# One wait in the weight-load queue of a mixture-of-experts encoder step: the last two down weights are asked for one gather later

## The chip, the cores and the metric

The kernel runs on one core of one Trainium2 chip. The metric is the time of one launch on the device in microseconds (us), and of several runs the median is given. The engines are TensorE (PE in the profile; PEld is its weight load), VectorE (DVE), ScalarE (ACT), GpSimd (POOL) and SyncE (SP). SP and POOL here mostly issue transfers, which the core's 16 DMA engines carry out.

## The reference: a streaming encoder layer with 16 experts

The layer takes 512 prompt rows and 64 sample rows of width 1024. It normalizes them, projects them, runs a pooling mixer beside a differential attention, projects back, and then adds a mixture of experts. Only the expert part matters here:

```python
h2 = rmsnorm(x, g_ffn)
# one of 4 groups by argmax, the 2 best of its 4 experts, softmax weights times the group's probability
for e in range(N_EXPERTS):                                  # 16
    he = jax.nn.silu(h2 @ w_gate[e]) * (h2 @ w_up[e])       # 1024 -> 256
    moe = moe + combine[..., e:e + 1] * (he @ w_down[e])    # 256 -> 1024
x = x + moe
y = rmsnorm(x, g_final)
```

Each row goes through two experts. All data is float32.

## The kernel before

The front half (projections, pooling, attention, output projection, router) is not touched. The expert part runs the 16 experts one after another, at positions i = 0 to 15; `expert_at(i)` says which expert stands at a position. "The fifteenth expert" is position 14, and the last two are positions 14 and 15. Each expert takes at most 128 rows in a tile of 128.

**Weights.** Each position needs three blocks of 1 MB: gate, up and down. They live in a ring of four slots: slot 0 is `ring0`, slots 1 and 2 lie in `region_a`, slot 3 in `region_w`. So position 14 is in `region_a` and position 15 in `region_w`. All weight loads are issued by SP, in program order. The loop `for i in range(E - RING)` runs i = 0 to 11. It waits for the gate and up products of position i, asks for gate and up of position i + 4 (`load_gate_up`), then waits for the down product of position i - 1 (`down_done`) and for the rows of position i + 2 (`xg_loaded`, lines 563 and 564), and asks for the down block of position i + 3 (`load_down`). After the loop, lines 569 and 570 wait for the down product of position 11 and ask for the down block of position 15. SP has nothing else to issue after that. The three blocks of one slot count up one semaphore, `ring_loaded[slot]`.

**Rows.** POOL gathers the normalized rows of each position from `h2_rows` (`h_rows` in the profile) into one of two tiles `xg` in `region_x` (`gather_h2`, helper line 707, semaphores `xg_loaded[0]` for even positions and `xg_loaded[1]` for odd ones). It also gathers the running sums from `summed_rows` into `xacc`, which lies in `mix` (`gather_acc`, line 707), stores the sums back (`store_acc`, line 712) and stores finished rows (`store_out`, line 712, twice per position). All of these go through one queue, q0 in the profile; the weight loads of SP go through q1.

**The order on PE,** written out by hand in `expert`: for position i it waits for the transposed rows (`xT_act`) and for all three weight blocks (`ring_loaded`, line 1311), runs gate and up (line 1224, 64 matmuls; line 1232 for position 15), waits for the rows of position i + 1 (line 1320) and transposes them (line 1217, 8), and runs the down product of position i - 1 (lines 1264, 1265, 1269). In position 14 it also runs the down product of 14 itself.

**ACT** (loop from line 1669): sum of squares of position i - 2, silu of position i (line 1660), copy of the transposed rows of i + 1 with the gain (`rows_out`, line 1639), and `wd_his(i + 1)`, a rounded copy of the next down block (line 1653). In i = 13 it makes the copy of both block 14 and block 15, and both wait for `ring_loaded` of their slot (line 1643). **DVE** makes the remainder of the same blocks (`wd_los`, line 2229), the product of silu and up (`he_out`, lines 2214 to 2216), and adds the weighted down product to the sums (`add_rows`, line 2239), once the gather of the sums has landed.

The line in question, on SP, and the wait on PE that the block answers to:

```python
if i >= 1:
    sp.wait_ge(down_done, 2 * i)                                  # line 563
    sp.wait_ge(xg_loaded[i % 2], 16 * ((i + 2) // 2 + 1))         # line 564
    load_down((i - 1) % RING, expert_at(i - 1 + RING))            # line 565
...
pe.wait_ge(ring_loaded[u], it * 48 + 48)                          # line 1311
```

Of the kernel before, what the change touches and what calls it, by code (L numbers as in the profile page):

```python
# [54 lines left out]
E = G * EPG  # L55
# [6 lines left out]
RING = 4  # L62
# [22 lines left out]
def expert_at(i):  # L85

    return i % G * EPG + i // G


def build(nc, x_prompt, x_sample, cache_k, cache_v, state_pool, g_mix, w_in, w_pool, pool_scale,  # L90
# [4 lines left out]
    with ctx:  # L95
# [12 lines left out]
        def sems(name, n):  # L108
            return [sem(f"{name}{i}") for i in range(n)]
# [292 lines left out]
        xg_loaded = sems("xg_loaded", 2)  # L402
# [56 lines left out]
        def _(sp):  # L459
# [15 lines left out]
            def load_gate_up(slot, e, signal=None):  # L475
                load_gate(slot, e, signal)
                load_up(slot, e, signal)
# [9 lines left out]
            def load_down(slot, e, signal=None):  # L487
                signal = signal or ring_loaded[slot]
                sp.dma_start(wd_sb[slot], wd_v[DS(e, 1)].rearrange("a p c n -> (a p) c n")).then_inc(signal, 16)
# [69 lines left out]
            for i in range(E - RING):  # L559
                sp.wait_ge(up_full, i + 1)  # L560
                load_gate_up(i % RING, expert_at(i + RING))
                if i >= 1:
                    sp.wait_ge(down_done, 2 * i)
                    sp.wait_ge(xg_loaded[i % 2], 16 * ((i + 2) // 2 + 1))
                    load_down((i - 1) % RING, expert_at(i - 1 + RING))
                if i == 2:
                    sp.wait_ge(routed, 1)
                    sp.dma_start(gfin, g_final.rearrange("(a d) -> a d", a=1).to_broadcast([P, D])).then_inc(gains_loaded, 16)
# [1843 lines left out]
```

## Time and profile before

| | |
|---|---|
| median of 3 runs | 433.28 us (432.04 to 435.11) |
| the profiled execution's own time | 431.96 us |
| its span, first to last instruction | 430.1 us |
| PE busy | 410.4 us (95%) |
| q1 (weight loads and other loads of SP) | 71.97 MB, 45.0% of the DMA engines' span |
| q0 (gathers and stores of POOL) | 18.93 MB, 12.3% |

Durations below come from the one profiled execution, whose time stands 1.32 us under the median. Times such as 381.96 are microseconds from the start of the span. "us to landing" is the time from the issue of a transfer to the arrival of its last part.

### The profile page before, as it was taken

To read this page: it belongs to the slowest core of one execution; us is meant where nothing else is said; L and a number is where in the kernel's file an instruction comes from. 1 tells how busy PE (TensorE), PEld (TensorE's weight loads), DVE (VectorE), ACT (ScalarE), POOL (GpSimd) and SP (SyncE) were. 2 spreads that over 40 slices of the span, in tenths; PEclk is the share of its full clock that TensorE was granted. 3 is DMA by queue.
4 is the path that set the end of the run, shared out by engine and by line. 5 is a ranking of instruction groups with operands and counts; after the bars stand their busy time and mean duration, and the time that the engine had idled before them with its cause. 6 is when DMAs were issued, how large, how long until landed. Compare 5 with 4: busy or idle time off the path is not lost.

```text
span 430.1 us, 7798 instructions
## 1 busy us (share of the span) xinstructions
PE 410.4 (95%) x2922; PEld 358.8 (83%) x2923; DVE 274.6 (64%) x663; ACT 197.6 (46%) x486; POOL 127.1 (30%) x210
## 2 busy tenths in 40 slices
PE   7899999999999999999998899999999999998992
PEld 3687999997876886787885899999999999988991
DVE  3846430805759898636456898655557777756984
ACT  6476230705565766332222734444545555544623
POOL 2012000200034325261001313333335555554443
PEclk9999999999999999999999999999999999999997
DMA  8851704406000039923225689999999999987221
GB/s 274 312 175 50 233 2 142 164 2 203 2 1 3 0 130 420 392 109 149 98 99 194 193 333 421 340 400 375 360 348 346 380 329 365 349 320 248 98 87 51
DMA packets 32074, 91.37 MB, mean 212 GB/s; under 512 B 11200, under 2 KB 11712, under 8 KB 27942
## 3 DMA queue, kind: packets, MB, share of 16 engines
q1 hardware_dynamic: 20790, 71.97, 45.0%
q0 software_dynamic: 11248, 18.93, 12.3%
q8 instruction: 21, 0.34, 0.4%
q14 instruction: 15, 0.12, 0.1%
HBM read 86.38 MB, written 26.01 MB: 261 GB/s over the span
## 4 chain that ended last, share of the span: by engine, by line
PE 79%; DMA 6%; DVE 6%; ACT 4%; issue 3%; POOL 0%; SPq 0%; DVEq 0%; ACTq 0%; POOLq 0%
PE ps L1224 22%; PE ps L834 10%; PE ps L836 9%; PE ps L835 9%; DMA region_x<-h_rows,lists 5%; PE ps L1264 3%; PE ps L1265 3%; PE ps L1269 3%; PE ps L1217 3%; PE ps L998 2%; PE ps L963 2%; PE ps L1232 2%; DMA region_w<-in_w_in 1%; PE ps L981 1%; PE ps L1034 1%
## 5 line engine op out<-in xcount | busy, mean ns | idle before, releaser
L1224 PEld LDWEIGHTS ps<-region_p,region_a 128*128 128x128 f32 x512 | 58.3, 192 | 1.0 <-DVE region_p L2105 0.4
L1224 PE MATMUL ps<-region_p,region_a 128*128 128x128 f32 x512 | 58.5, 276 | 0.0
L836 PE MATMUL ps<-region_a_r,region_w_r 128*128 128x288 f32 x192 | 56.6, 295 | 0.0
L834 PE MATMUL ps<-region_a_r,ring_r 128*128 128x288 f32 x128 | 40.6, 317 | 0.0
L835 PE MATMUL ps<-region_a_r,ring_r 128*128 128x288 f32 x128 | 37.8, 295 | 0.0
L836 PEld LDWEIGHTS ps<-region_a_r,region_w_r 128*128 128x128 f32 x192 | 36.1, 188 | 0.0
L1639 ACT ACTIVATE region_p<-ps,gffn_sb 128x128 f32<-128x128 f32 x116 | 31.6, 383 | 8.5 <-PE ps L1217 8.5
L834 PEld LDWEIGHTS ps<-region_a_r,ring_r 128*128 128x128 f32 x128 | 24.1, 188 | 6.8 <-issue 3.3
L1224 PEld LDWEIGHTS ps<-region_p,ring 128*128 128x128 f32 x256 | 29.1, 192 | 0.8 <-DVE region_p L2127 0.5
L707 POOL DMA_INDIRECT region_x<-h_rows,lists x13 | 16.7, 1282 | 44.3 <-DVE slot_w L2208 44.3
L1224 PE MATMUL ps<-region_p,ring 128*128 128x128 f32 x256 | 29.3, 276 | 0.4 <-DVE region_p L2127 0.4
L1660 ACT ACTIVATE region_t<-ps 128x256 f32<-128x256 f32 x15 | 5.7, 381 | 51.4 <-PE ps L1224 51.4
L2239 DVE SCALAR_TENSOR_TENSOR mix<-ps,slot_w,mix 128x1024 f32<-128x1024 f32 x15 | 19.2, 1282 | 14.0 <-DMA mix<-summed_rows,lists 7.1
L1835 DVE TENSOR_SCALAR region_q<-ps 128x288 f32<-128x288 f32 x8 | 3.7, 458 | 33.9 <-PE ps L836 33.9
L835 PE MATMUL ps<-region_w_r,mix_r 128*128 128x512 f32 x64 | 25.1, 392 | 0.0
L2214 DVE TENSOR_TENSOR region_t_r<-region_t,ps 128x256 fp32r<-128x256 f32 x15 | 6.3, 419 | 29.4 <-ACT region_t L1660 29.4
L1264 PE MATMUL ps<-region_q_r,region_t_r 128*128 128x512 f32 x60 | 24.7, 411 | 0.0
L835 PEld LDWEIGHTS ps<-region_a_r,ring_r 128*128 128x128 f32 x128 | 24.1, 188 | 0.0
L1500 ACT ACTIVATE region_p<-ps,negm 128x128 f32<-128x128 f32 (+4 forms) x40 | 20.7, 527 | 5.8 <-DVE negm L1867 5.8
L712 POOL DMA_INDIRECT summed_rows<-mix,lists x12 | 17.4, 1452 | 16.5 <-DVE mix L2239 15.0
L1224 PEld LDWEIGHTS ps<-region_p,region_w 128*128 128x128 f32 x192 | 21.9, 192 | 0.2
L712 POOL DMA_INDIRECT out_y_prompt<-region_x,lists x12 | 12.1, 1004 | 33.5 <-DVE region_x L2255 29.9
(381 smaller groups left out, 1033.6 us busy)
## 6 DMA issues: line engine op xcount, KB each, us to landing
region_a<-in_w_gate SPq DMA_DIRECT2D x8, 1024.0 KB, 9.6
region_a<-in_w_up SPq DMA_DIRECT2D x8, 1024.0 KB, 18.7
region_a<-in_w_down SPq DMA_DIRECT2D x8, 1024.0 KB, 18.9
region_w<-in_w_in SPq DMA_DIRECT2D x2, 2048.0 KB, 10.0
region_w<-in_w_out SPq DMA_DIRECT2D x2, 2048.0 KB, 7.9
ring<-in_w_gate SPq DMA_DIRECT2D x4, 1024.0 KB, 8.7
ring<-in_w_up SPq DMA_DIRECT2D x4, 1024.0 KB, 18.3
ring<-in_w_down SPq DMA_DIRECT2D x4, 1024.0 KB, 13.3
```

The source lines that it names most:

```text
L707: pool.indirect_dma_start(out=dst, out_offset=None, in_=src, in_offset=bass.IndirectOffsetOnAxis(ap=at, axis=0), bounds_check=bound[n], oo ...
L712: pool.indirect_dma_start(out=dst, out_offset=bass.IndirectOffsetOnAxis(ap=at, axis=0), in_=src, in_offset=None, bounds_check=bound[n], oo ...
L834: pe.matmul(out, lhs_hi, rhs_hi, start=first, stop=False)
L835: pe.matmul(out, lhs_hi, rhs_lo, start=False, stop=False)
L836: return pe.matmul(out, lhs_lo, rhs_hi, start=False, stop=last)
L1217: ins = pe.transpose(ps[:, k // 4, (k % 4) * P:(k % 4 + 1) * P], src[:, k, :], ident[:, :])
L1224: ins = pe.matmul(ps[:, 2 + b, (first + c) * P:(first + c + 1) * P], w[:, k, c * P:(c + 1) * P], xT[:, b, k, :], start=(k == 0), stop=(k = ...
L1264: pe.matmul(ps[:, bank + half, :], he_hi[:, b, c, :], w_hi[:, c, n], start=(c == 0), stop=False)
L1265: pe.matmul(ps[:, bank + half, :], he_hi[:, b, c, :], wd_lo[u][:, c, n], start=False, stop=False)
L1500: ins = act.activation(prob[0:m, n % 2, c, 0:w], ps[0:m, 2 * (n % 2) + c, 0:w], ACT.Exp, bias=negm[0:m, n % 2, c:c + 1], scale=-1.0, accum ...
L1639: return act.activation(xT[:, b, k, :], ps[:, k // 4, (k % 4) * P:(k % 4 + 1) * P], ACT.Copy, scale=gffn_sb[:, k:k + 1])
L2239: dve.scalar_tensor_tensor(acc, ps[:, bank:bank + 2, :], slot_w[:, w:w + 1], acc, ALU.mult, ALU.add).then_inc(added, 1)
```

## The change

```diff
                 sp.wait_ge(up_full, i + 1)
                 load_gate_up(i % RING, expert_at(i + RING))
                 if i >= 1:
+                    n = i + 3 if i == E - RING - 1 else i + 2
                     sp.wait_ge(down_done, 2 * i)
-                    sp.wait_ge(xg_loaded[i % 2], 16 * ((i + 2) // 2 + 1))
+                    sp.wait_ge(xg_loaded[n % 2], 16 * (n // 2 + 1))
                     load_down((i - 1) % RING, expert_at(i - 1 + RING))
```

For i = 1 to 10 the wait is the same as before. In the last turn, i = 11, SP waited for the rows of position 13 ahead of the request for down block 14; now it waits for the rows of position 14. The request for down block 15 follows in the same queue, behind the same wait. No instruction is added or taken away.

## Rows read from the trace of the kernel before

**Rows 1.** The page: PE and VectorE busy, the queues, the chain by engine

```profile
PE 410.4 (95%) x2922; PEld 358.8 (83%) x2923; DVE 274.6 (64%) x663; ACT 197.6 (46%) x486; POOL 127.1 (30%) x210
PE 79%; DMA 6%; DVE 6%; ACT 4%; issue 3%; POOL 0%; SPq 0%; DVEq 0%; ACTq 0%; POOLq 0%
```

**Rows 2.** Timeline of PE, 382 to 412: start, duration, instruction, [idle before <- releaser]

```profile
381.95 1.09 PE L1217 MATMUL ps<-ident,region_x 128*128 128x128 f32 x8 [0.50 <-DMA region_x<-h_rows,lists]
...
385.84 7.31 PE L1224 MATMUL ps<-region_p,region_a 128*128 128x128 f32 x64
...
394.32 1.09 PE L1217 MATMUL ps<-ident,region_x 128*128 128x128 f32 x8 [1.17 <-DMA region_x<-h_rows,lists]
...
398.01 7.31 PE L1224 MATMUL ps<-region_p,region_a 128*128 128x128 f32 x64
...
408.77 0.39 PE L1264 MATMUL ps<-region_q_r,region_t_r 128*128 128x512 f32 x1
...
411.49 7.31 PE L1232 MATMUL ps<-region_p,region_w 128*128 128x128 f32 x64
```

**Rows 3.** Timeline of SP's issues, the last of them

```profile
370.87 0.60 SPq L485 DMA_DIRECT2D region_w<-in_w_up  x1
381.96 0.38 SPq L489 DMA_DIRECT2D region_a<-in_w_down  x1
386.03 0.38 SPq L489 DMA_DIRECT2D region_w<-in_w_down  x1
```

**Rows 4.** Timeline of POOL: the gathers of rows 14 and 15

```profile
372.61 1.34 POOL L707 DMA_INDIRECT region_x<-h_rows,lists  x1 [1.36 <-DVE slot_w L2208]
...
384.49 1.01 POOL L707 DMA_INDIRECT region_x<-h_rows,lists  x1 [0.56 <-DVE slot_w L2208]
```

**Rows 5.** DMA issues of single stretches at 370 to 386: last number is us to landing

```profile
region_w<-in_w_up SPq DMA_DIRECT2D x1, 1024.0 KB, 18.1
region_a<-in_w_down SPq DMA_DIRECT2D x1, 1024.0 KB, 11.8
region_w<-in_w_down SPq DMA_DIRECT2D x1, 1024.0 KB, 11.2
region_x<-h_rows,lists POOLq DMA_INDIRECT x1, 21.7
region_x<-h_rows,lists POOLq DMA_INDIRECT x1, 16.1
```

**Rows 6.** DMA queues 389 to 394.3: packets, MB, share of 16 engines

```profile
q1 hardware_dynamic: 268, 1.03, 47.6%
q0 software_dynamic: 327, 0.44, 22.5%
```

**Rows 7.** The same view, 394.3 to 397.3

```profile
q0 software_dynamic: 320, 0.44, 42.5%
q1 hardware_dynamic: 29, 0.09, 7.7%
```

**Rows 8.** DMA issues at 229 to 236 and 239 to 248: two earlier down blocks

```profile
ring<-in_w_down SPq DMA_DIRECT2D x1, 1024.0 KB, 4.8
region_a<-in_w_down SPq DMA_DIRECT2D x1, 1024.0 KB, 7.8
```

**Rows 9.** Timeline of ACT, 395 to 406

```profile
395.45 2.17 ACT L1639 ACTIVATE region_p<-ps,gffn_sb 128x128 f32<-128x128 f32 x8 [0.82 <-PE ps L1217]
398.27 1.99 ACT L1653 CAST region_q_r<-region_a 128x1024 fp32r<-128x1024 f32 x2 [0.65 <-PE ps L1269]
400.17 1.99 ACT L1653 CAST ring_r<-region_w 128x1024 fp32r<-128x1024 f32 x2
402.06 1.05 ACT L1666 ACTIVATE region_q<-mix 128x1024 f32<-128x1024 f32 x1
...
405.36 0.39 ACT L1660 ACTIVATE region_t<-ps 128x256 f32<-128x256 f32 x1 [2.15 <-PE ps L1224]
```

**Rows 10.** Timeline of VectorE, 391 to 407

```profile
391.89 1.28 DVE L2239 SCALAR_TENSOR_TENSOR mix<-ps,slot_w,mix 128x1024 f32<-128x1024 f32 x1 [3.40 <-DMA mix<-summed_rows,lists]
...
402.92 2.35 DVE L2229 TENSOR_TENSOR region_w_r<-region_w,ring_r 128x1024 fp32r<-128x1024 f32 x2
405.77 0.42 DVE L2214 TENSOR_TENSOR region_t_r<-region_t,ps 128x256 fp32r<-128x256 f32 x1 [0.49 <-ACT region_t L1660]
```

## The prediction, made before the changed kernel was run

> **What bounds the kernel now.** I read the page first. PE is busy for 410.4 of the 430.1 us and carries 79% of the chain that ended last [rows 1]. A change in the loads can only matter where PE stands waiting for a transfer, so I looked next at PE's timeline around the edit, and then at what the transfers in flight there cost each other.
>
> The edit acts once, in the last turn of SP's loop. At that place PE waits twice for rows: 0.50 us before the transposes of rows 13 and 1.17 us before those of rows 14, which start at 394.32 [rows 2]. From 394.32 PE runs without a gap of its own through the transposes, the down product of position 12, gate and up of position 14 (from 398.01) and gate and up of position 15 (from 411.49) [rows 2]. The reader should see the small size of what can be won: if rows 14 were there when gate and up of position 13 end, at 385.84 + 7.31 = 393.15, PE would start 1.17 us sooner, and no more. The 0.50 us before rows 13 cannot be won, because that wait ends at 381.95, before the first moved request (381.96) [rows 2, 3].
>
> Next the transfers. Rows 14 are asked for at 372.61 and take 21.7 us, so they land at about 394.3 [rows 4, 5]. Down block 14 is asked for at 381.96 and lands 11.8 us later, at 393.8. Block 15 is asked for at 386.03 and lands 11.2 us later, at 397.2 [rows 3, 5]. The up block 15, asked for at 370.87, lands at 370.87 + 18.1 = 389.0 [rows 3, 5].
>
> **The change, part by part.** It adds and removes no instruction, so the sum has no busy time in it, only shifts.
>
> *What moves.* Request 14 moves from 381.96 to the landing of rows 14, call it R. Request 15 moves from 386.03 to R + 0.4 (one issue takes 0.38 us [rows 3]); its own wait, for the down product of 11, was over at 386.03. Nothing else is queued behind these on SP: its loop is over, and what follows waits for the end of the kernel. POOL's queue is not moved past anything and keeps its order.
>
> *Who waits for the moved blocks.* PE before gate and up of position 14 (block 14) and of 15 (block 15), since one semaphore counts all three blocks of a slot. ACT in its rounded copies, at 398.27 and 400.17 [rows 9]. DVE behind ACT, at 402.92 for block 15 [rows 10].
>
> *How early R becomes.* No row shows rows 14 without the two down blocks, so I bound R. The late bound is today's 394.3: the gather may be held by its own queue. The early bound is 389.0: up block 15 is in flight until then and is not moved, and the slowest of the engines serve it next to the gather. Between 389.0 and 394.3 q1 carries nothing but down blocks and takes 47.6% of the engines, while q0 takes 22.5% [rows 6]. If the engines that end last split their time about evenly between q0 and q1, q0 needs half of those 5.3 us alone, so R = 389.0 + 2.6 = 391.6. That is my value, an estimate. It is before 393.15, so PE's 1.17 us would go.
>
> The Trainium skill, DMA: Bandwidth & Descriptors, "Queues, rings and completion order", says that a DMA engine takes turns between the queues that have work on it, a packet at a time. By that rule the even split, and with it R near 391.6, would hold; a gather held by its own queue alone would contradict it.
>
> *How long block 14 takes from R.* The two nearest rows of a 1 MB down block on engines that were not full are 4.8 us (nothing else in flight at issue) and 7.8 us (gathers and stores of POOL beside it) [rows 8]. The busy end is 11.8 us [rows 5], with an up block queued ahead and a second down block behind. At R the up block is gone, but q0 is not idle: between 394.3 and 397.3 it still holds 42.5% of the engines against 7.7% for q1 [rows 7], and rows 15 are on their way from 384.49 for 16.1 us, to 400.6 [rows 4, 5]. That is nearer to the first two rows than to the third. I take a little under the middle of 4.8 and 7.8, 5.9 us. Block 14 then lands at 391.6 + 5.9 = 397.5.
>
> *The sum on PE.* With rows 14 in time, PE is ready for gate and up of 14 at 398.01 - 1.17 = 396.84. The copy of the transposed rows moves along with the transposes (it ends at 395.45 + 2.17 = 397.62 today [rows 9], so at 396.45). Block 14 at 397.5 is now what ends last: PE starts at 397.5 in place of 398.0, which is a gain of 0.5 us. The sum by its terms: -1.17 (the wait for rows 14 is gone), +0.66 (the new wait for block 14). Against the profiled execution: 431.96 - 0.5 = 431.5; against the median 433.28 - 0.5 = 432.8 us.
>
> *The cover of block 15.* It would land at about 2 to 4 us after block 14, so near 400 to 401. ACT takes it after block 14's copy, then needs 1.99 us for its own copy and about 1.2 for a sum of squares before silu of position 14, which starts at 405.36 [rows 9]. So a landing up to about 402 costs ACT nothing. Beyond that silu and the product behind it slide, and the down product of 14 needs them at 408.77 [rows 2]; from silu to that product it took 405.36 to 405.77 + 0.42 = 0.83 us [rows 9, 10]. So block 15 may land up to 408.77 - 0.83 - 1.2 - 1.99 = 404.7 before PE stands. Gate and up of 15 need it at 411.49, and also the copy of rows 15 behind silu, which leaves a similar margin. I put this part at nothing. The cover is 404.7 - 401 = 3.7 us thick; behind it each us costs one.
>
> *The sums.* The gather of the running sums holds DVE up to 391.89 [rows 10]. It stands in the same queue ahead of rows 14 and can only land sooner. DVE's work there is not what PE waits for, so nothing is counted.
>
> **The rivals.**
>
> *A. Full gain.* Block 14 lands by 396.84, which needs R + 4.8 <= 396.84, R at most 392.0. PE starts 1.17 us sooner: 432.1 us. For it: the DMA engines are half idle after 391. Against it: q0's backlog [rows 7].
>
> *B. Early gather, late block cancel exactly,* or the gather was held elsewhere and the block is in time: no change, 433.3 us. That the new wait never blocks is excluded, since rows 14 land at 394.3 and SP gets past the other wait before 381.96.
>
> *C. The gather is not freed (slower).* The place is the wait of PE for slot 2 before gate and up of position 14. If R stays at 394.3, because the gather is held by its own queue of stores and gathers, block 14 lands at 394.3 + 5.9 = 400.2 and PE starts 2.2 us late: 435.5 us. With 4.8 and 7.8 us it is +1.1 to +4.1, so 434.4 to 437.4. It decides from R + landing > 398.01 on. For it: q0 stays busy after q1 has nearly emptied [rows 7], so the gather's own queue is long. Against it: q1 took twice q0's share just before rows 14 landed [rows 6].
>
> *D. The block is as slow as today.* 391.6 + 11.8 = 403.4, 5.4 us late: 438.7 us. For it only the rows of the busy stretch [rows 5]; against it that q1 then holds these two blocks and nothing more. The Trainium skill, DMA: Bandwidth & Descriptors, "Rules for kernel authors", says to issue a transfer early and wait for it late, so that its fixed cost lies under other work; it speaks against this change, and C and D are what it would look like here.
>
> *E. Block 15 late on ACT.* From its request at 392.0 it would have to take over 12.7 us to pass 404.7, more than the 11.2 and 11.8 us of the busy rows [rows 5]. At 14 us it would be 1.3 us past the margin: 434.6 us.
>
> **How the numbers follow.** Two measurements of this kernel can be told apart from about 1% on, 4.3 us. Forecast 0.44 (own range 432.1 to 434.7: R = 391.6 with 4.8 to 7.8 us gives -1.17 to +1.4), A 0.17, B 0.10, C 0.18, D 0.06, E 0.02, and 0.03 for a gain over 1% by something that I don't see, as no wait in reach is that long. C ends between 434.4 and 437.4; I count 0.05 of it, and D, as slower by over 1%: 0.11. Faster by over 1%: 0.03. Within 1%: 0.86. The likeliest time is 432.8. The range goes from 431.6 (A, less half a us for the spread of the runs) to 436.4, which takes in C with up to 6.8 us of landing and E, and leaves out D and the end of C.
>
> **What the profile after would show.** Request 14 on SP starts at R, with request 15 0.4 us behind; R between 391 and 393 confirms the first step, R near 394.3 is C. The transposes of rows 14 on PE show no wait and start 1.17 us closer to the end of gate and up of 13. Gate and up of 14 show a short new wait, for block 14, of 0 to 1 us; over 2 us is C or D, and the landing time of the block tells which. The silu of 14 should follow gate and up of 14 at once, as now; if the copies at line 1653 stand right before it, E has happened. The prediction is wrong if the down blocks land over 8 us after their request or if the gather does not move.

## The result, and the profile after

The changed kernel takes 436.1 us (median of 22 runs, 432.39 to 440.37) against 433.19 us before (22 runs, 431.83 to 436.75). The ratio is 1.0061, with a 95% interval of 1.0042 to 1.0080: slower by 2.6 us, 1.8 to 3.5. It compares fast runs alone: three slow ones of the changed kernel (439.39 to 440.37 us) are left out of it, and with them in the medians stand 2.9 us apart. The profiled execution took 434.94 us, with a span of 433.2 us against 430.1.

Timeline of SP after the change. It answers to [rows 3]; the two requests moved from 382 and 386 to 391.

```profile
371.58 0.48 SPq L485 DMA_DIRECT2D region_w<-in_w_up  x1
391.14 0.38 SPq L489 DMA_DIRECT2D region_a<-in_w_down  x1
391.56 0.47 SPq L489 DMA_DIRECT2D region_w<-in_w_down  x1
```

DMA issues of the stretches 372 to 374 and 391 to 392 after the change, last number us to landing. They answer to [rows 5].

```profile
region_x<-h_rows,lists POOLq DMA_INDIRECT x1, 17.8
...
region_a<-in_w_down SPq DMA_DIRECT2D x1, 1024.0 KB, 8.1
region_w<-in_w_down SPq DMA_DIRECT2D x1, 1024.0 KB, 12.2
```

Rows 14 (asked for at 373.32) land at 391.1 after 17.8 us, where it was 21.7 before. Block 14 lands 8.1 us after its request, at about 399.3, and block 15 at 403.8.

Timeline of PE after the change. It answers to [rows 2] (every line number is one higher than before).

```profile
386.21 7.30 PE L1225 MATMUL ps<-region_p,region_a 128*128 128x128 f32 x64
393.36 1.04 PE L1218 MATMUL ps<-ident,region_x 128*128 128x128 f32 x8
...
399.40 9.01 PE L1225 MATMUL ps<-region_p,region_a 128*128 128x128 f32 x64 [2.27 <-DMA region_a<-in_w_down]
408.24 1.04 PE L1218 MATMUL ps<-ident,region_x 128*128 128x128 f32 x8
...
414.59 7.30 PE L1233 MATMUL ps<-region_p,region_w 128*128 128x128 f32 x64
```

Three things are to be seen. The wait of 1.17 us for rows 14 is gone (no bracket at 393.36). A wait of 2.27 us for block 14 has come in its place, at 399.40. And the 64 matmuls of gate and up of 14 take 9.01 us, where the same 64 take 7.30 at 386.21. The busy time by stretches, with the granted clock as the eighth number of a row (after the five engines' busy times), shows why (1.00 is full speed):

```profile
core 0: us, PE busy (x) PEld busy (x) DVE busy (x) ACT busy (x) POOL busy (x), PEclk, DMA share, GB/s
399.40:400.50 1.10, 1.10 (x10) 1.10 (x11) 0.14 (x1) 1.10 (x2) 0.80 (x2) 1.00 0.47 179
400.50:403.90 3.40, 3.40 (x19) 3.40 (x18) 2.22 (x2) 0.85 (x2) 1.69 (x2) 0.50 0.32 94
403.90:408.00 4.10, 4.10 (x38) 4.10 (x38) 2.36 (x2) 2.97 (x4) 0.00 (x0) 1.00 0.15 54
```

From 400.5 to 403.9 PE ran at the lower level, 1.2 GHz in place of 2.4, and did 19 matmuls in 3.4 us. The fall came 1.1 us after PE had started again from its wait.

The two profiles add up by stages on PE. From the start of gate and up of 13 to that of 14 it was 398.01 - 385.84 = 12.17 us [rows 2] and is 399.40 - 386.21 = 13.19: +1.02. From there to gate and up of 15 it was 411.49 - 398.01 = 13.48 and is 414.59 - 399.40 = 15.19: +1.71, the clock. From there to the end it is 18.6 in both. With 0.37 us that this execution had lost before gate and up of 13, the sum is 3.10 us, the 433.2 - 430.1 of the spans.

### The profile page after: what moved, and what is told of

The parts are those of the page before. It is cut to its first block, busy times and chain, and to the rows that moved or that the text cites. A ratio compares the mean times of both kernels' runs of the same rounds, so it can differ in the third digit from the quotient of the medians.

```text
span 433.2 us, 7799 instructions
## 1 busy us (share of the span) xinstructions
PE 412.9 (95%) x2923; PEld 360.5 (83%) x2923; DVE 274.9 (63%) x663; ACT 197.8 (46%) x486; POOL 125.2 (29%) x210
## 3 DMA queue, kind: packets, MB, share of 16 engines
q0 software_dynamic: 11248, 18.93, 12.2%
## 4 chain that ended last, share of the span: by engine, by line
PE 78%; DMA 7%; DVE 6%; ACT 4%; issue 3%; POOL 0%; SPq 0%; DVEq 0%; ACTq 0%; POOLq 0%
PE ps L1225 22%; PE ps L835 10%; PE ps L837 9%; PE ps L836 9%; DMA region_x<-h_rows,lists 4%; PE ps L1265 3%; PE ps L1266 3%; PE ps L1270 3%; PE ps L1218 2%; PE ps L999 2%; DMA region_a<-in_w_down 2%; PE ps L964 2%; PE ps L1233 2%; DMA region_x<-in_x_prompt 1%; PE ps L982 1%
## 5 line engine op out<-in xcount | busy, mean ns | idle before, releaser
L1225 PEld LDWEIGHTS ps<-region_p,region_a 128*128 128x128 f32 x512 | 59.9, 196 | 3.5 <-issue 2.7
L1225 PE MATMUL ps<-region_p,region_a 128*128 128x128 f32 x512 | 60.2, 280 | 2.3 <-DMA region_a<-in_w_down 2.3
L1225 PE MATMUL ps<-region_p,region_w 128*128 128x128 f32 x192 | 22.0, 275 | 0.0
## 6 DMA issues: line engine op xcount, KB each, us to landing
region_a<-in_w_down SPq DMA_DIRECT2D x8, 1024.0 KB, 17.8
ring<-in_w_down SPq DMA_DIRECT2D x4, 1024.0 KB, 12.2
```

Of the source, the lines that this page charges most:

```text
L1225: ins = pe.matmul(ps[:, 2 + b, (first + c) * P:(first + c + 1) * P], w[:, k, c * P:(c + 1) * P], xT[:, b, k, :], start=(k == 0), stop=(k = ...
```

## The experiments

The theory at the start, theory 1: the loss is PE's new wait for block 14 plus the lower clock behind it; the block is late because it shares the engines with what GpSimd has in q0. Rivals were that holding the requests back hurts by itself, by idle DMA engines and late blocks (theory 2); that block 15, asked for right behind, slows block 14 (theory 3); and that the clock fell by chance or for another cause. Ratios are to the kernel before, run on the same chip.

**Only block 15 held back.**

```diff
# against the kernel before
             sp.wait_ge(down_done, 2 * (E - RING))
+            sp.wait_ge(xg_loaded[0], 16 * ((E - 2) // 2 + 1))
             load_down(RING - 1, expert_at(E - 1))
```

> The kernel before, with one wait added: the request for down block 15 also waits for the rows of position 14; block 14 is asked for at its old place, behind the rows of position 13. Theory 1 (the loss of the changed kernel is PE's new wait for block 14 and the lower clock behind it): block 14 lands near 393.8 as before, PE has no wait for it, the granted clock stays at full speed up to the last product, and the time is at or slightly under the one before, ratio 0.997 to 1.000. Theory 2 (holding requests back leaves the DMA engines idle and makes everything behind them late, block 15 included): block 15 lands past 404, ACT stands before silu of 14, ratio 1.004 or more.

432.72 us, ratio 0.9975 (0.9948 to 1.0001). PE of this kernel:

```profile
386.92 7.30 PE L1225 MATMUL ps<-region_p,region_a 128*128 128x128 f32 x64
395.66 1.09 PE L1218 MATMUL ps<-ident,region_x 128*128 128x128 f32 x8 [1.43 <-DMA region_x<-h_rows,lists]
399.34 7.30 PE L1225 MATMUL ps<-region_p,region_a 128*128 128x128 f32 x64
```

Rows 14 come no sooner: PE still stands 1.43 us for them, 8.7 us after the start of gate and up of 13 (8.5 before, 4.9 in the changed kernel). So block 14 in flight is enough to hold them; it landed at 395.5 itself, 0.2 us ahead of the rows. Block 15, asked for at 395.68, lands 7.8 us later, and PE does not wait for it. Holding this request back does not hurt by itself.

**Block 15 behind block 14.**

```diff
# against the changed kernel
             sp.wait_ge(down_done, 2 * (E - RING))
+            sp.wait_ge(ring_loaded[RING - 2], 48 * (E // RING))
             load_down(RING - 1, expert_at(E - 1))
```

> The changed kernel, but down block 15 is asked for only once block 14 has landed. Theory 3 (block 14 took 8.1 us because block 15, asked for 0.4 us behind it, shares the engines): block 14 lands about 6 us after its request, PE's wait of 2.3 us shrinks under 0.5 us, the clock stays up, ratio about 0.998. Theory 1 (the 8.1 us come from the start of the transfer and from the gathers and stores of POOL): block 14 still takes about 8 us, the wait and the lower clock stay, and block 15 lands 6 to 8 us after block 14, at about 406, which adds a wait of 1 to 3 us at silu of 14: ratio 1.006 to 1.012.

435.82 us, ratio 1.0064 (1.0037 to 1.0092). DMA issues at 391 and at 399.8, and PE:

```profile
region_a<-in_w_down SPq DMA_DIRECT2D x1, 1024.0 KB, 8.1
region_w<-in_w_down SPq DMA_DIRECT2D x1, 1024.0 KB, 5.2
```

```profile
399.84 9.01 PE L1226 MATMUL ps<-region_p,region_a 128*128 128x128 f32 x64 [2.52 <-DMA region_a<-in_w_down]
```

Alone in q1, block 14 takes the same 8.1 us. Theory 3 has fallen. Theory 1 had expected one more wait from block 15; that missed, since block 15 took only 5.2 us. In the last 1.3 us before block 14 landed the 16 engines were busy for only 6% of the time. So its last parts came late on a few engines while most were free, and a mean share of the engines does not show how long a block will take.

**Down blocks with semaphores of their own.**

```diff
# against the changed kernel
+        tail_down = w_v_loaded[0:2]
-            load_down(...)                          # blocks 14 and 15
+            load_down(..., tail_down[0 or 1])
-                pe.wait_ge(ring_loaded[u], it * 48 + 48)
+                pe.wait_ge(ring_loaded[u], it * 48 + (32 if left in (0, 1) else 48))
+                act.wait_ge(tail_down[i - (E - 2)], 32)   # in wd_his of 14 and 15
```

> The changed kernel, but down blocks 14 and 15 count semaphores of their own, which ACT waits for; PE starts gate and up of 14 and 15 as soon as those two blocks of the slot are there. Requests stay where the change put them. Theory 1: PE's wait of 2.3 us and the lower clock behind it are gone, PE runs through from the transposes of 14, with perhaps 0.3 us before the down product of 14: ratio 0.997 to 1.000, 1.2 us of gain at most. Theory 2: the late blocks are needed by ACT and VectorE anyway, so the wait only moves to the down product of 14 or to gate and up of 15, and the ratio stays at 1.004 or more.

432.65 us, ratio 1.0004 (0.9974 to 1.0034). The loss is gone, in PE's wait and in the clock (at full speed up to the end of PE's work), but no gain is left either. VectorE and then PE of this kernel:

```profile
400.08 2.36 DVE L2234 TENSOR_TENSOR region_a_r<-region_a,region_q_r 128x1024 fp32r<-128x1024 f32 x2 [1.01 <-ACT region_q_r L1658]
404.70 2.36 DVE L2234 TENSOR_TENSOR region_w_r<-region_w,ring_r 128x1024 fp32r<-128x1024 f32 x2 [2.25 <-ACT ring_r L1658]
```

```profile
396.68 7.30 PE L1226 MATMUL ps<-region_p,region_a 128*128 128x128 f32 x64
...
410.34 7.30 PE L1234 MATMUL ps<-region_p,region_w 128*128 128x128 f32 x64
420.62 0.50 PE L1245 MATMUL ps<-ring_r,region_t_r 128*128 128x512 f32 x1 [1.60 <-DVE region_t_r L2227]
```

PE reaches gate and up of 15 1.15 us sooner than before (410.34 against 411.49), and then stands 1.60 us for VectorE, which had stood 3.3 us for the two late blocks. Both expectations are half right here: PE's wait was the loss, and the late blocks eat the gain on VectorE.

**The same semaphores on the kernel before,** as a control.

> The kernel before with nothing but the semaphores of their own for down blocks 14 and 15; the requests stay at 382 and 386. PE does not wait for either block in the kernel before, so theory 1 says no change: ratio 0.999 to 1.001, rows 14 landing about 21.7 us after their request. Rival (the wait for the slot's third block held PE without the profile showing it, and part of what own semaphores did for the changed kernel was this): ratio 0.997 or less.

433.73 us, ratio 1.0000 (0.9973 to 1.0027); rows 14 took 21.9 us. The semaphores alone do nothing.

**Block 15's work on ACT and VectorE one position later.**

```diff
# against the kernel with own semaphores; in wd_his on ACT and in wd_los on VectorE
-                    if i == E - 3:
+                    if i == E - 2:
```

> The kernel with semaphores of their own for down blocks 14 and 15, and ACT's rounded copy and VectorE's remainder of block 15 made one position later (behind silu and the rows of 15, and behind the sum of position 13). In the run before it block 15 landed at 403.6, VectorE stood 2.25 us for it and PE then stood 1.60 us before the last down product. Theory 1: with block 15 off the way of silu of 14, the last product waits no longer, PE keeps its 1.15 us, the ratio is 0.996 to 0.998. Rival: VectorE's row of work is full from 396 to the end whatever its order, so the last product waits as long as in the run before: ratio about 1.000.

433.8 us, ratio 1.0024 (0.9996 to 1.0053). The last product still waits 1.40 us for VectorE. The rival holds: VectorE stood 1.63 us for the copy of block 14 and 1.38 us for silu instead, and its timeline shows no further gap in which to make that up before the last product.

**PE kept running in the wait.**

```diff
# against the changed kernel, in expert()
+                if left == 1:
+                    pe.wait_ge(idx_ready, E + EARLY + 1)
+                    keep_running(10, 7)
                 pe.wait_ge(xT_act, i + 1)
                 pe.wait_ge(ring_loaded[u], it * 48 + 48)
```

> The changed kernel with 10 more matmuls of a constant tile (into a free bank, results not used) between the down product of 12 and the wait for block 14: about 2.3 us of PE work in place of PE's 2.3 us of idle time. Theory 1: the wait itself costs 0.5 us beside before and the clock fall behind it 1.7 us; with PE kept running the clock stays at its higher level, gate and up of 14 take 7.3 us in place of 9.0, ratio 1.000 to 1.002. Rival (the clock falls there by chance or because of the DMA load, not because PE stood): the clock falls as in the changed kernel, ratio 1.006.

434.63 us, ratio 1.0023 (0.9996 to 1.0050).

```profile
398.24 2.33 PE L901 MATMUL ps<-ones 128*128 128x512 bf16 x10
401.25 7.38 PE L1225 MATMUL ps<-region_p,region_a 128*128 128x128 f32 x64 [0.68 <-DMA region_a<-in_w_down]
```

Gate and up of 14 start as late as in the changed kernel (8.27 us after the request for block 14, against 8.26), but take 7.38 us in place of 9.01. In this profile the clock stays at full speed through the wait and up to the end of PE's work. Of the 2.6 us of loss over the runs, 1.0 is left (-0.2 to 2.2), in line with the +1.02 of the wait, though the two kernels' intervals overlap a little. (In its own profile the stage from the start of gate and up of 13 to that of 14 is 1.60 us longer than before, because rows 14 landed 0.6 us later than in the changed kernel.) So the clock falls where PE stands 2.27 us and not where the stand is filled to 0.68 us.

**PE made to stand, loads untouched.**

```diff
# against the kernel before, in expert(); the second kernel waits for FC * E
+                if left == 1:
+                    pe.wait_ge(wd_hi_ready, FC * (E - 1))
```

> The kernel before, its loads untouched, with one wait added on PE: gate and up of 14 also wait until ACT has made the rounded copy of block 14, about 2.2 us after PE was ready (400.2 in place of 398.0). Theory 1 (PE's standing still for 2.3 us is what lowers the granted clock): the clock falls about 1 us after PE starts again, gate and up of 14 take 9.0 us, and the time grows by 2.2 + 1.7 = 3.9 us, ratio 1.009. Rival (the fall belongs to the moved loads): gate and up of 14 stay at 7.3 us, the time grows by 2.2 us, ratio 1.005.

> The kernel before with a longer wait on PE in the same place: gate and up of 14 also wait for ACT's rounded copy of block 15, so PE stands about 4.1 us in place of 0 (the run with a wait of 2.14 us kept the clock up in its profile but had a lower mean clock over its runs than the kernel before). Theory 1 (PE's standing lowers the granted clock, by chance at 2.2 us and more surely the longer it stands): the clock falls shortly after PE starts again, gate and up of 14 take about 9.0 us, the time grows by 4.1 + 1.7 = 5.8 us, ratio 1.013. Rival (the fall in the changed kernel has nothing to do with PE standing): clock up, 7.3 us, ratio 1.0095.

The first took 436.25 us, ratio 1.0077 (1.0048 to 1.0107), the second 439.95 us, ratio 1.0147 (1.0113 to 1.0181). PE of the first, then of the second:

```profile
400.43 7.41 PE L1224 MATMUL ps<-region_p,region_a 128*128 128x128 f32 x64 [2.14 <-ACT region_q_r L1655]
```

```profile
405.56 10.29 PE L1224 MATMUL ps<-region_p,region_a 128*128 128x128 f32 x64 [4.03 <-ACT ring_r L1655]
```

Stretches of the second:

```profile
401.00:404.70 3.70, 0.53 (x3) 0.10 (x1) 2.87 (x4) 3.08 (x4) 1.24 (x2) 1.00 0.42 162
404.70:411.60 6.90, 6.04 (x28) 6.04 (x29) 4.41 (x4) 1.85 (x3) 2.75 (x2) 0.51 0.24 74
```

With 4.03 us of standing the clock was low from 404.7, while PE still stood, to 411.6, and the product took 10.29 us, more than the 9.0 that I expected. With 2.14 us the profiled execution kept its clock (7.41 us), against the expectation. Over its runs the ratio gives +3.3 us for 2.14 us of standing (2.1 to 4.6), so a fall in part of the runs is likely but not shown; the longer wait gives +6.4 us (4.9 to 7.8) for 4.03. So standing alone lowers the clock, without any moved load: the wait of 4.03 us did. Of the profiled waits of a little over 2 us in this place the one of 2.14 brought no fall and those of 2.27 and 2.52 did. Of the 14 kernels profiled here no other shows a fall between 385 and 412. The clock also falls where no edit reaches: in four of the profiles (only block 15 held back, the longer wait, block 15 first, and the second kernel with GpSimd held) it was low for 3.4 to 7 us from 234 or 236 on, in the others there not at all. What brings these on is left open here; they are part of the spread of the runs, and a reason to compare two profiles by stages and not by their whole spans.

**Block 15 first, block 14 behind the rows of 14,** with own semaphores.

> Semaphores of their own for down blocks 14 and 15, and the two requests exchanged: block 15 at its old time, about 386, block 14 behind the rows of position 14. Theory 1 (the rows of 14 are slowed by whatever down block is in flight with them): with one block in flight from 386 rows 14 land between 391.1 and 394.3, at about 393, and block 14 lands about 8 us later, at 401; ACT takes both blocks by 405, PE is not late: ratio 0.997 to 1.000. Rival (only a block asked for before 386 slows them, since it stands in front): rows 14 land at 391 as in the changed kernel.

433.77 us, ratio 1.0012 (0.9982 to 1.0041). SP and PE:

```profile
389.26 0.38 SPq L490 DMA_DIRECT2D region_w<-in_w_down  x1
395.50 0.38 SPq L490 DMA_DIRECT2D region_a<-in_w_down  x1
```

```profile
389.02 7.30 PE L1228 MATMUL ps<-region_p,region_a 128*128 128x128 f32 x64
396.16 1.04 PE L1221 MATMUL ps<-ident,region_x 128*128 128x128 f32 x8
...
424.50 0.50 PE L1247 MATMUL ps<-ring_r,region_t_r 128*128 128x512 f32 x1 [1.62 <-DVE region_t_r L2229]
```

Rows 14 landed at about 395.5, 6.5 us after the start of gate and up of 13: between 4.9 (no down block in flight) and 8.5 (both), as expected. So block 15 slows the rows too when it is the one in flight. Block 14 took 9.7 us, VectorE was late again, and PE stood 1.62 us for it before the last product, where no lateness was expected.

**GpSimd's transfers thinned out.**

```diff
# against the changed kernel: copies of 16 short rows, with the same semaphores, in place of
-    store_acc(10), store_acc(11), store_out(9), store_out(10), store_out(11), gather_acc(12), gather_acc(13)
```

> The changed kernel with most of GpSimd's transfers around block 14 taken out: the stores of the sums of positions 10 and 11, the stores of the finished rows of 9, 10 and 11, and the gathers of the sums of 12 and 13 are each replaced by a copy of 16 short rows, so those outputs are left out or computed from other sums. Theory 1 (block 14 takes 8.1 us because it shares the engines with q0's backlog): it lands 4.8 to 6 us after its request, PE does not wait for it, the clock does not fall there. Rival (8.1 us are the block's own time from a cold start of q1): still about 8 us.

A single run, 430.92 us, with those outputs left out or computed from other sums. DMA issues at 391.7 and 392.1, and PE:

```profile
region_a<-in_w_down SPq DMA_DIRECT2D x1, 1024.0 KB, 4.8
region_w<-in_w_down SPq DMA_DIRECT2D x1, 1024.0 KB, 7.8
```

```profile
386.26 7.30 PE L1237 MATMUL ps<-region_p,region_a 128*128 128x128 f32 x64
393.41 1.04 PE L1230 MATMUL ps<-ident,region_x 128*128 128x128 f32 x8
397.02 7.31 PE L1237 MATMUL ps<-region_p,region_a 128*128 128x128 f32 x64
```

Block 14 takes 4.8 us, PE has neither of the two waits and the clock stays up. From the start of gate and up of 13 to the end it is 429.1 - 386.26 = 42.8 us, against 44.3 before; that includes the work left out. Block 15 was asked for 0.4 us behind, as in the changed kernel, so 3.3 of the 8.1 us come from q0's traffic.

**GpSimd's next transfers held, nothing left out,** an attempt at a version that beats both.

```diff
# against the kernel with own semaphores, in GpSimd's loop; the second kernel waits for tail_down[0]
+                if i == E - RING:
+                    pool.wait_ge(tail_down[1], 32)
```

> The changed kernel with semaphores of their own for down blocks 14 and 15, and GpSimd holds its next transfers (the finished rows of 10, the sums of 11, the gather of 13's sums, asked for at 389 to 394) until block 15 has landed. Nothing is left out. Theory 1 (q0's transfers are what makes the two blocks slow, and the late blocks on VectorE are what ate the gain of own semaphores): blocks land in about 6 and 9 us in place of 8.1 and 12.3, VectorE's waits of 0.9 and 2.3 us for them shrink under 1 us together, the last down product waits under 0.5 us: ratio 0.996 to 0.998. Rival (the backlog already in q0 at 391 is enough, or the held transfers come late at VectorE): ratio 1.000 or more.

> The same, but GpSimd waits only for block 14. Theory 1: block 14 lands in about 6 us, block 15 in 10 to 11, between the run with both held and the one with none: ratio 0.997 to 1.000. Rival: 1.000 or more.

437.08 us, ratio 1.0087 (1.0052 to 1.0121), and 434.4 us, ratio 1.0026 (0.9998 to 1.0054). In both, the blocks land in 7.4 and 9.5 us, only 0.7 and 2.8 sooner, so most of block 14's delay is backlog that was in q0 at its request already. VectorE and PE of the first show the price:

```profile
413.25 1.28 DVE L2246 SCALAR_TENSOR_TENSOR mix<-ps,slot_w,mix 128x1024 f32<-128x1024 f32 x1 [1.51 <-DMA mix<-summed_rows,lists]
417.11 1.28 DVE L2246 SCALAR_TENSOR_TENSOR mix<-ps,slot_w,mix 128x1024 f32<-128x1024 f32 x1 [2.57 <-DMA mix<-summed_rows,lists]
```

```profile
421.71 0.47 PE L1247 MATMUL ps<-ring_r,region_t_r 128*128 128x512 f32 x1 [2.16 <-DVE region_t_r L2229]
425.35 0.80 PE L1247 MATMUL ps<-ring_r,region_t_r 128*128 128x512 f32 x1 [1.48 <-DVE region_t_r L2229]
```

The held gathers of the sums come late, PE stands 2.16 and 1.48 us for VectorE in the last down product, and from 422.6 on, 0.9 us after the first of these stands, the clock is at its lower level. The rival was right; no version tried is faster than the kernel before beyond its interval.

## Why the prediction was wrong

**The landing of rows 14: right.** R = 391.6 forecast, 391.1 measured. The up block 15 landed at 388.3, and from then to 391.1 q1 carried nothing: the rows needed 2.8 us of q0 alone, where the prediction had 2.6. In the stretch from 389 q0 moved 278 packets in 2.1 us, where before it moved 327 in 5.3 [rows 6], about twice the pace. That fits an even split between q0 and q1, and the Trainium skill's rule of taking turns (DMA: Bandwidth & Descriptors, "Queues, rings and completion order") agrees with it: 21.7 us with both blocks in flight, 17.8 with none. It repeats: 20.6 to 22.2 us in the four profiled kernels with both blocks in flight, 17.4 to 18.8 in the eight with neither. The run with block 15 alone held back shows that block 14, asked for at 382, is enough for the whole effect; block 15 alone has part of it (20.0 us).

**The wait for rows 14 goes: right.** The transposes start without a wait.

**The landing of block 14: wrong in size, and first to fail.** The prediction took 5.9 us, "a little under the middle of 4.8 and 7.8"; it was 8.1 us, above both rows and in four other kernels as well, and over the 8 us that the prediction had named as the sign of being wrong (block 15 took 12.2). I had seen that q0 held 42.5% of the engines at that time [rows 7], and still placed the value nearer to the row of the empty engines; the other row, 7.8 us, had GpSimd's transfers beside it as here and was off by only 0.3. With q0 thinned it is 4.8 us. An earlier landing also calls new transfers: the sums of 11 landed sooner too, so GpSimd asked to store them at 391.77, just behind block 14's request, where it had been 393.45. Holding that store and the transfers next to it took 0.7 us off block 14. The term for PE's new wait was 0.66 us and measured 2.27. With the old 1.17 gone that is +1.1 (+1.02 from start to start), where the forecast had -0.5. This alone turns the sign.

**The clock: left out.** The sum had no term for what PE's standing costs behind itself. In the profile it is 1.71 us, the larger half of the loss. The filled wait takes it away, the wait alone brings it back at 4 us. The mean clock of the runs points the same way: 0.9892 over the 19 runs of the changed kernel that the ratio counts and 0.9914 over 35 of the one before; as half the time spent at the lower clock is lost, 0.0022 of 432 us is about 1.0 us (1.5 with all 22 runs), so the share of the clock over the runs may be smaller than in the profile.

The measured time lies inside the stated range, but that is luck: the range was stretched to 436.4 for rival C. C had the late block at +1.1 to +4.1 us, and the loss lies in there, but not by C's mechanism, as the gather was freed. In kind it is between the forecast and D (gather freed, block late), plus a clock term that none of them had.

**The cover of block 15: wrong.** I put its latest harmless landing at 404.7, by counting ACT's copies, silu and the product. That leaves out VectorE's own remainder of block 15, 2.35 us, which stands ahead of the product of silu and up in VectorE's order [rows 10]. With PE's wait out of the way block 15 landed at 403.6, which is the edge of that margin once PE runs 1.15 us sooner. PE did not wait for the down product of 14, but it stood 1.60 us ahead of that of 15, since VectorE waits for the copy and has no gap from there on. In the changed kernel this stayed hidden, because PE was later still.

**The full gain, rival A,** needed both blocks about as fast as on empty engines. The run with thin q0 is what it would look like. The Trainium skill's rule to issue a transfer early and wait for it late (DMA: Bandwidth & Descriptors, "Rules for kernel authors"), named with rival D, was the better guide to the sign: with the request 9.2 us later the kernel is 2.6 us slower.

## What to carry to other kernels

A transfer that is asked for behind the landing of another has only the work left before its first reader to hide under (here 6.0 us, from 391.1 to 397.1, for a landing of 8.1), so price it from rows with the other queue's backlog beside them and not from rows on empty engines. Count what PE's standing does to the clock as a term of its own: here 2.3 us of waiting cost 1.7 more. And when a load moves, check every engine that reads it down to the end of the kernel; the one with no slack (VectorE here) takes back what the faster path gained.

## What the runs showed of the hardware that was not expected

PE kept its clock for 1.1 us after a wait of 2.27 us and then fell to the lower level for 3.4 us; a wait of 2.14 us brought no fall in its profiled execution, one of 2.52 us did, and one of 4.03 us brought 6.9 us at the lower level, beginning 0.9 us before PE started again. A block of 1 MB took 8.1 us with the second block 0.4 us behind it and also with nothing behind it, 4.8 us with GpSimd's queue thinned, and 5.2 us when it was asked for at 399.8, with the engines at 6% just before.
